# A hybrid SSD and GLA layer on eight cores: a sixth buffer for sample states, norms that end earlier, and eight empty slots ahead of the second recurrences

**Trace summary.** The page is one execution under the profiler, slowest core; times in us unless marked ns, Lnnn a source line. Parts: engine busy times, 40 slices in busy tenths (PEclk is TensorE's granted clock), DMA queues, the critical chain, the costliest instruction groups (busy, mean ns, idle before and its releaser), DMA issues.

```text
span 1433.5 us, 25240 instructions; the slowest of 8 cores (1424.6 to 1433.5 us)
## 1 busy us (share of the span) xinstructions
PE 1356.6 (95%) x7717; PEld 721.6 (50%) x7789; DVE 857.9 (60%) x1613; ACT 539.7 (38%) x1263; POOL 379.2 (26%) x512
## 2 busy tenths in 40 slices
PE   4999999899989899999889988999999999999996
PEld 1344444344456566665445433444444565665664
DVE  1544454547669667776845655767677554454656
ACT  3301001468533233335667644333423442103025
POOL 1000010201334344443610343445444220100002
PEclk9999999899999999999999999999999999999998
DMA  8953543376788777685466782766674443635533
GB/s 191 225 91 68 76 73 62 56 168 151 166 186 236 179 118 124 116 136 96 87 150 160 179 160 56 151 137 123 114 147 93 72 67 56 120 63 89 103 66 134
DMA packets 107953, 173.60 MB, mean 121 GB/s; under 512 B 26392, under 2 KB 63280, under 8 KB 107824
## 3 DMA queue, kind: packets, MB, share of 16 engines
q0 software_dynamic: 26784, 86.16, 38.6%
q1 hardware_dynamic: 81040, 85.84, 21.0%
HBM read 219.95 MB, written 38.16 MB: 180 GB/s over the span
## 4 chain that ended last, share of the span: by engine, by line
PE 81%; DVE 7%; issue 4%; DMA 4%; ACT 2%; POOL 1%; SPq 1%; DVEq 0%; ACTq 0%; POOLq 0%
PE pd L932 80%; DMA b_x<-xT 2%; DVE b_xn L1453 2%; DVE b_buf L1453 1%; DMA b_buf<-st_gla 1%; DMA b_qkb<-qkb_t 1%; DVE b_x L1453 1%; ACT b_buf L1196 1%; DVE b_gT L1453 1%; PE pd L1143 1%; PE pd L1080 0%; SPq L1983 0%; DVE b_xdt L1450 0%; ACT b_rstd L1196 0%; DVE b_buf L1530 0%
## 5 line engine op out<-in xcount | busy, mean ns | idle before, releaser
L932 PE MATMUL pd<-b_xn,b_ring 128*128 128x384 bf16 (+3 forms) x4003 | 782.4, 352 | 32.1 <-DVE b_xn L1453 23.7
L932 PEld LDWEIGHTS pd<-b_xn,b_ring 128*128 128x128 bf16 (+1 forms) x4040 | 394.9, 99 | 389.7 <-issue 63.7
L932 PE MATMUL pd<-b_gT,b_ring 128*128 128x384 bf16 (+2 forms) x1784 | 332.2, 343 | 2.0 <-DVE b_x L1453 0.7
L1196 ACT ACTIVATE b_buf<-pd 128x384 f32<-128x384 f32 (+1 forms) x268 | 143.8, 538 | 505.4 <-PE pd L932 448.3
L1453 DVE SCALAR_TENSOR_TENSOR b_buf<-b_buf,pd 128x384 f32<-128x384 f32 (+1 forms) x220 | 133.5, 607 | 296.3 <-ACT b_buf L1196 296.2
L1725 POOL DMA_DIRECT2D b_ring<-wst x186 | 104.5, 562 | 676.3 <-PE pd L932 627.7
L932 PEld LDWEIGHTS pd<-b_gT,b_ring 128*128 128x128 bf16 x1800 | 172.9, 98 | 147.0 <-issue 3.2
L1453 DVE SCALAR_TENSOR_TENSOR b_x<-pd,b_x 128x384 f32<-128x384 f32 (+2 forms) x328 | 191.0, 596 | 77.2 <-PE pd L932 76.2
L1450 DVE TENSOR_TENSOR b_gT<-b_buf,pd 128x384 bf16<-128x384 f32 (+1 forms) x220 | 133.3, 606 | 41.0 <-PE pd L932 33.6
L932 PE MATMUL pd<-b_ring,b_xn 128*128 128x512 bf16 x394 | 95.1, 387 | 2.7 <-DVE b_x L1453 1.7
L1453 DVE SCALAR_TENSOR_TENSOR b_xn<-b_x,b_pv,b_rstd 128x384 bf16<-128x384 f32 (+1 forms) x92 | 74.7, 835 | 24.6 <-ACT b_rstd L1196 24.5
(11 more groups left out here) (156 smaller groups left out, 1075.5 us busy)
## 6 DMA issues: line engine op xcount, KB each, us to landing
b_ring<-wst POOLq DMA_DIRECT2D x120, 512.0 KB, 7.0
b_ring<-wst POOLq DMA_DIRECT2D x32, 384.0 KB, 6.2
b_ring<-wst POOLq DMA_DIRECT2D x32, 320.0 KB, 5.4
b_bca<-acum_t SPq DMA_DIRECT2D x17, 512.0 KB, 8.9
zg_t<-b_buf SPq DMA_DIRECT2D x28, 256.0 KB, 4.3
b_qkb<-qkb_t SPq DMA_DIRECT2D x17, 384.0 KB, 7.4
b_x<-xT SPq DMA_DIRECT2D x3, 1536.0 KB, 14.3
b_xc<-xc_t SPq DMA_DIRECT2D x17, 256.0 KB, 5.8
```

Of the source, the lines that this page charges most:

```text
L932: return e.matmul(out, lhsT=lhsT, rhs=rhs, start=start, stop=stop)
L1196: return e.activation(out=out, in_=in_, func=func, **kw)
```

**Old kernel.**

| what | before |
|---|---|
| median of 3 runs | 1437.77 us (1434.47 to 1512.12) |
| profiled execution, its own time | 1435.08 us |
| span of the slowest core (core 2) | 1433.5 us |
| spans of all cores | 1424.6 to 1433.5 us |
| mean granted TensorE clock of core 2 | 0.980 |
| PE busy | 1356.6 us (95%) |
| DVE busy | 857.9 us (60%) |
| ACT busy | 539.7 us (38%) |
| POOL busy | 379.2 us (26%) |
| DMA moved | 173.60 MB, mean 121 GB/s |

**Computes.**

```python
def _layer(x, ssd0, conv0, gla0, ...):
    x = x + 0.5 * _swiglu(_rms(x, g_ffn1), w_ffn1_in, w_ffn1_out)
    mix, new_state = _mixer(_rms(x, g_mix), ssd0, conv0, gla0, w_in, conv_w, conv_b, ...)
    x = x + mix
    x = x + 0.5 * _swiglu(_rms(x, g_ffn2), w_ffn2_in, w_ffn2_out)
    return x, new_state
...
    y_prompt = _rms(xp, g_final)
    y_sample = _rms(xs, g_final)
```

**Change tried.** Sample states get six buffers instead of five (the sixth uses a block buffer and the room of `STb`), and each is loaded three sequences ahead of its use instead of two; within a slot SQb now stands before SQa. In the first group of an FFN, but for the first half's first FFN, the norm woven in ends four units before the tile's last unit. In the first part of the projections it ends two units before. The second recurrences have eight empty slots ahead of them instead of four.

```diff
--- before.py
+++ after.py
@@ -161,7 +161,7 @@
 
 NR = 6
 NPA = 4
-NSB = 5
+NSB = 6
 
 
 NOB = 8
@@ -248,7 +248,8 @@
             for ti in range(nt):
                 fa = [(k, f, h, g, m, ti) for m in ms[:HEAD[f, h]] for k in ("FA", "FU")]
                 n = norms(ti)
-                out += ahead(fa, n, 4) if n and n[0][0] == "NS" else weave(fa, n)
+                m = len(fa) - 4 if f or h else len(fa)
+                out += (ahead(fa[:m], n, 4) if n and n[0][0] == "NS" else weave(fa[:m], n)) + fa[m:]
             ms = ms[HEAD[f, h]:]
         for m in ms:
             for ti in range(nt):
@@ -287,7 +288,8 @@
             part += [("DT", h), q[0], ("GA", h, ti), ("DU", h)] + nxt[:1] + [q[1]]
         else:
             part += q
-        out += ahead(part, norms(ti), 3)
+        m = len(part) - 2 if ti == 0 else len(part)
+        out += ahead(part[:m], norms(ti), 3) + part[m:]
 
     xb = [(cc, ti) for cc in range(8) for ti in range(nt)]
     zg = [("TM", h, w, c) for w in "zg" for c in CHUNKS[h]]
@@ -329,7 +331,7 @@
     s = [[("R", 0), ("gq1", 0)], [("seg", 0), ("gq2", 0)], [("xs", 0), ("gt", 0), ("scm", 0), ("LDqkb", 1), ("LDa", 1)], [("xd", 0)],
          [("att", 0), ("om0", 0)], [("SQa", 0)]]
     for q in range(1, 16):
-        s.append([("SQa", q), ("SQb", q - 1)])
+        s.append([("SQb", q - 1), ("SQa", q)])
     s.append([("SQb", 15), ("LDv", 1)])
     s.append([("y0", 0), ("LDxc", 1)])
     s.append([("tz", 0), ("o4a", 0), ("LDz", 1)])
@@ -350,7 +352,7 @@
 
 def rec_slots(h, offset):
 
-    slots = [[]] * 7 + sample_slots() if h == 0 else [[], [], [], []]
+    slots = [[]] * 7 + sample_slots() if h == 0 else [[]] * 8
     ps = [p for p in CHUNKS[h] if p > 0]
     start = len(slots)
     for i, p in enumerate(ps):
@@ -511,7 +513,7 @@
 
             b = ring[turn[kind] % len(ring)]
             turn[kind] += 1
-            if b in (0, 1, 2) and u[0] not in ("Y2",) and u[1] == 1 and b not in self.states:
+            if b in (0, 1, 2, 3) and u[0] not in ("Y2",) and u[1] == 1 and b not in self.states:
                 self.states[b] = last[b]
                 last[b] = None
                 i["states"] = i.get("states", []) + [b]
@@ -869,9 +871,9 @@
             pos[0] += n * (2 if dt == F32 else 1)
             return a.bitcast(F32) if dt == F32 else a
 
-        S = [carve(512, F32), carve(512, F32), ST] + buf[0:2]
+        S = [carve(512, F32), carve(512, F32), ST] + buf[0:2] + [buf[3]]
         Sb = [carve(512) for _ in range(2)]
-        G = [v3(carve(256, F32), 2), v3(carve(256, F32), 2), SG] + [v3(buf[2][:, 256 * k:256 * k + 256], 2) for k in range(2)]
+        G = [v3(carve(256, F32), 2), v3(carve(256, F32), 2), SG] + [v3(buf[2][:, 256 * k:256 * k + 256], 2) for k in range(2)] + [v3(STb.bitcast(F32), 2)]
         Gb = [v3(carve(256), 2) for _ in range(2)]
         Cm = [v3(carve(256), 2) for _ in range(2)]
         qm = [v3(carve(512), 4) for _ in range(2)]
@@ -920,7 +922,7 @@
 
         def last_stores(at, b):
 
-            for n in {0: ["S3"], 1: ["S4"], 2: ["G3", "G4"]}[b]:
+            for n in {0: ["S3"], 1: ["S4"], 2: ["G3", "G4"], 3: ["S5"]}[b]:
                 at.wait_ge("os" + n, 16 * len(range(int(n[1]), 16, NSB)))
 
         with nc.Block() as block:
@@ -1827,8 +1829,8 @@
                     tt(hs(s), hs(s), bc(decS.rearrange("p (q h) -> p q h", q=16)[:, q, :].unsqueeze(2), [128, 8, 64]), ALU.mult).then_inc(sem["sdec"], 1)
 
                 def zero(p):
-                    for b in "SG":
-                        at.wait_ge("os%s2" % b, 16 * len(range(2, 16, NSB)))
+                    for n in ("S2", "G2", "G5"):
+                        at.wait_ge("os" + n, 16 * len(range(int(n[1]), 16, NSB)))
                     e.memset(ST, 0.0).then_inc(sem["zero"], 1)
                     e.memset(STb, 0.0).then_inc(sem["zero"], 1)
                     e.memset(SG, 0.0).then_inc(sem["zero"], 1)
@@ -1940,9 +1942,8 @@
                 def LS(q):
                     k = q % NSB
                     at.wait_ge("pe", N1F["pe"] + 1)
-                    if q in (3, 4):
-                        for b in (q - 3, 2):
-                            at.wait_ge(*P.states[b])
+                    for b in {3: (0, 2), 4: (1, 2), 5: (3,)}.get(q, ()):
+                        at.wait_ge(*P.states[b])
                     at.wait_ge("osS%d" % k, 16 * (q // NSB))
                     e.dma_start(out=S[k], in_=sssd_d[q]).then_inc(sem["lsS%d" % k], 16)
                     at.wait_ge("osG%d" % k, 16 * (q // NSB))
@@ -1956,8 +1957,8 @@
                     e.dma_start(out=ogla_s_d[q].rearrange("p (b v) -> p b v", b=2), in_=G[k]).then_inc(sem["osG%d" % k], 16)
 
                 def SQa(q):
-                    if q + 2 < 16 and q >= 1:
-                        LS(q + 2)
+                    if q + 3 < 16:
+                        LS(q + 3)
 
                 def y(p):
                     if p == NCH - 1:
```

**Forecast.** The prediction took TensorE, busy 95% of the span, to bound the kernel. Its terms 5 + 3.5 + 8 = 16.5 us off 1437.8 gave 1421 us, 1.1% faster; range 1411 to 1435 us.

**Outcome.** Change in run time: -0.33%.

| what | before | after |
|---|---|---|
| median time | 1435.33 us (6 runs) | 1430.66 us (1428.85 to 1476.11, 6 runs) |
| ratio, 95% interval | | 0.9967 [0.9955, 0.9978] |
| profiled execution, its own time | 1435.08 us | 1428.85 us |
| spans of the cores | 1424.6 to 1433.5 us | 1418.6 to 1427.3 us |

The change makes the kernel 0.33% faster: 4.7 us, where 16.5 us were forecast.

The account below looks back on a forecast made before the run.

Parts of the forecast that it names:

- What bounds it: Whole kernel: TensorE, busy 95% of the span; the change wins only where it idles or runs at low clock afterwards.
- The earlier norms: In 386:408, TensorE idled 3.7 us for normalised tiles from VectorE; norms ending four units earlier would win 3.5 us.
- The sixth buffer: At sample states, around 476:484: one slot more lead covers the state-load wait, winning 5 of 6.8 us idle and low clock.
- The empty slots: In 820:890, second recurrences move some 14 us later, away from norms ahead of the second FFN: 8 of 13.9 us.
- The way to the other side: Slots packed 5% tighter and a further state load on full queues open new waits with low clocks: 1442 us, held unlikely.

**Why the prediction was wrong, and where it was right.**

**The main cause.** The measured 4.7 us come from the norms that end earlier. With only the two edits of the norms, and with five buffers and four slots as before, the kernel took 1429.62 us, ratio 0.9959 [0.9945, 0.9974]; the whole change beside it took 1429.52 us, ratio 0.9956 [0.9943, 0.9968]. Averaged over the cores and over the executions of that comparison, a core's span was 1430.1 us before, 1424.5 us with the norms alone and 1423.8 us with everything. The stages add up to this. The norms took 3.2 us off the stretch from the first FFN of half 1 to the first sample sequence (55.8 to 52.6 us) and 2.5 us off that between the output projections of the two halves (302.7 to 300.2 us, the mean of the two kernels with early norms and four slots), 5.7 us together. The sixth buffer took off 1.7 us, and the eight slots put about 1.0 us on (301.2 against 300.2 us). That makes 6.4 us, beside 6.3 us between the averages of 1430.1 and 1423.8 us.

**What bounds it: right.** The prediction said that TensorE bounds the kernel and that only its idle time and the low clock behind it can be won. TensorE's busy time stayed at 1357 us, and what moved was of these two kinds.

**The earlier norms, 3.5 us ahead of the sample sequences: the amount was right, and in part by luck.** The prediction took 3.5 of 3.7 us of idle time, read in one stretch of 22 us, and counted no low clock there. The whole stretch is 3.2 us shorter in the kernel with the norms alone and 3.0 to 3.6 us in all kernels with early norms. But idle time gave only about half of it: with the norms alone it fell from 6.2 to 4.7 us as a mean of the cores. The waits for norm tiles fell from 5.4 to 2.4 us, and 1.4 us came back as waits for VectorE's gate products, since the same tiles now stand closer between evictions. The rest is the clock: half of TensorE's busy time at its lower level, an estimate of what the low clock costs, fell from 3.2 to 1.3 us. What the second early norm would give between the output projections, 2.5 us, the prediction did not price by itself; it stood inside the term of the slots.

**The sixth buffer, 5 of 6.8 us: mis-sized, it measured 1.7 us.** The prediction expected a load issued one sequence earlier to win 5 us of idle time and low clock. There were two errors of size. The 6.8 us were read on core 2, the slowest, where one wait of 3.7 us met a clock of 0.91 and 0.83; the 8 cores before had between 0 and 4.4 us of such idle time, 2.6 us on average, and about 1.2 us of low clock by the same estimate, so 3.8 us and not 6.8. And a slot of lead, 4 us, was taken to cover the wait, while a state load at that point still took 13.00 us after, and 14.43 us before, with the DMA engines at a share of 1.05 and 0.93: in every profiled execution with six buffers some core still waited. In the time of the slowest core 1.7 us cannot be told from the noise: with five buffers the ratio to the kernel before was 0.9967, that of the whole change 0.9967 and 0.9956 in its two measurements.

**The empty slots, 8 of 13.9 us: this step failed.** The prediction saw that the norm ahead of the second FFN and the start of the recurrences collide on VectorE, and that eight slots move them apart. It put all norm waits of that stretch into this term, with the early end of the second norm. TensorE's waits for norm tiles did fall, from 8.3 to 3.2 us, but about 3 us of that are the early norm's: with it and four slots they were 5.0 and 5.4 us. The slots took off the other 2 us. (By the same working the clocks in the rows give 3.4 and not 3.6 us, so 13.7 us in all; that changes nothing.)

The error was to give what the moved steps would meet, "other norm work", 5.9 of the 13.9 us without following where each step lands. They land on the second norm. The step that makes `xdt` stands behind ScalarE's inverse root with its two table loads, and TensorE waits 4.0 us for it. At the last chunk, packed closer, `xdt` falls under three GpSimd operations, takes 2.9 instead of 0.7 us, and costs 1.8 us of wait with a clock of 0.57 behind. From the first unit of that FFN to the next output projection, means of the cores in us:

| kernel | stretch | TensorE idle | time at the lower clock level | half of its busy time there |
|---|---|---|---|---|
| before | 272.3 | 12.9 | 11.9 | 4.3 |
| early norms, four slots (two executions) | 270.0 | 11.8 | 9.2 | 3.4 |
| early norms, eight slots (three executions) | 271.7 | 11.8 | 9.7 | 4.7 |
| early norms, twelve slots | 268.2 | 11.3 | 0.0 | 0.0 |

The last column is an estimate of what the low clock cost. What is left of the stretch without it and without idle time is 255 us in the first three rows, and 257 us in the last, where some 2 us stay unexplained. Of the 8 us, then, nothing came: eight slots instead of four left the idle time as it was and put 1.3 us of low clock on. With four slots and everything else as in the change, the kernel took 1429.78 us, ratio 0.9950 [0.9935, 0.9965]. The 1.6 us that the whole change won between the output projections are the early norm's 2.5 us, less about 1.0 us that the slots gave back.

**The way to the other side: its mechanism was there, its size not.** The prediction named tighter slots and one more state load, whose new waits with a low clock behind them would bring 1442 us, a time that it did not add up from rows. A new wait from steps packed closer with a low clock behind it did open (the 1.8 us at the last chunk). With the new wait of 4.0 us it ate the gain of the slots, and the kernel did not get slower. From the further state load no new wait shows.

**The sum.** 1430.66 us lies inside the 1411 to 1435 us given, but the gain is 4.7 us and not 16.5. The slots' term and the buffer's made up 13 of the 16.5 us, and gave 0.7 us together as a mean of the cores.

What is open: with twelve empty slots in place of eight, the stretch between the output projections took 297.7 us instead of 301.2; the ratio was 0.9938 [0.9918, 0.9958], from two executions. That it beats eight slots in time is likely from the trace, but the intervals overlap. That GpSimd's operations are what makes `xdt` slow was not tried by itself; it rests on the trace, where it took over 0.71 us in those 208 of 1088 records alone that had 0.44 us or more of GpSimd's tensor operations beside them. The early norms in the FFNs and in the projections were not tried apart either, but the two stretches above hold FFN norms and make up all of the gain, and the projections of half 1 took 114.4 us before and 114.7 after.

**What to carry to other kernels.**

To move a block of work away from one collision, list what each of its steps will stand behind in the new place, on every in-order engine: here the 2 us that the slots won at the first norm were paid back at the second one, through ScalarE's chain, and at the last chunk. Price a wait by all cores and not by the slowest alone: the wait for a state was 0 to 4.4 us by core here, 2.6 us on average, and the forecast had taken 3.7. And a small edit of the order, a norm that ends four units earlier, was worth more than a buffer and a shift of the recurrences together.

**What the runs showed of the hardware.**

- One VectorE instruction, `xdt` (128x512 bf16 from two SBUF tensors), took 0.67 to 0.71 us with under 0.2 us of GpSimd's tensor operations beside it, 1.77 us for the second last chunk before, with 1.24 us of them beside it, and 2.90 to 3.07 us where three of them ran one after another beside it.
- ScalarE's switch to the inverse root and back, with what lies between, held up VectorE's evictions for 6.40 us.
- Idle time of 2.2 us on TensorE, in waits of 1.8 and 0.4 us, was followed by 4 us at a granted clock of 0.57. With twelve slots and idle time of 5.6 us broken into pieces of at most 1.3 us, the clock of the same FFN group stayed at 1.00 on all 8 cores; with eight slots, 7.2 us of idle time and one piece of 4.0 us, it was 0.92 in the 16 us around that piece.
